# Decoder layer with experts: results scattered by token, empty slots passed over, wider embedding panels, small projection second

## Chip, cores and metric

One Trainium2 chip, one of its cores. The metric is the device time of one execution in microseconds (us); lower is better. All data are float32.

## What is computed

One layer over 512 tokens of width 2048:

```python
mix = hybrid_mixer(x, w_in, ...)          # projection, SSD heads, sparse attention, w_out
h   = layer_norm(ALPHA * x + mix)
# router: top-1 of 8 groups, then top-2 of its 4 experts (32 experts in all)
y   = (silu(xblk @ w_gate[e]) * (xblk @ w_up[e])) @ w_down[e]   # 2048x512, 2048x512, 512x2048
ffn = gate[0] * y[first expert] + gate[1] * y[second expert]
ple = sigmoid(h @ ple_gate_w) * (p @ ple_w)                     # 2048x2048, 256x2048
out = layer_norm(ALPHA * h + ffn + ple)
```

Every token goes to two experts, so there are 1024 pairs of token and expert. The indexer's key and weight columns and the 16 dt columns of `w_in` (96 columns together) form the small projection; its key columns get a layer norm of their own.

## The kernel before

**Projection** (`run_projection`). x arrives in four tiles of 128 tokens and is transposed on TensorE; ScalarE (ACT) makes the high part `xhi`, VectorE (DVE) the low part `xlo`. The weights come in panels of 512 columns, each in four chunks of 1 MB that are split in the same way into `whi` and `wlo` (`high`, `low`). TensorE runs three products per tile (high*high, high*low, low*high; L313). Ahead of the first panel stands the small projection: SyncE (SP) loads `wsm_raw` (96 columns) and the norm's gain and bias right behind x, ACT and DVE split them, and TensorE runs 48 matmuls (L291), transposes the result, and only then begins panel 0.

**Mix and router** (`run_mix`). Scan, output projection, layer norm, then the router on DVE as a chain of small operations. Every expert has a block of CAP = 64 slots; 15 more blocks exist for experts with more than 64 tokens. The table `slot_token` says which row of `scr.h1` a slot takes; a slot that nobody has taken holds token 0. `scr.yb` holds the results in order of slots; its 15 further blocks are cleared with `zeros` (L969), as nothing may write them. `slot_i` holds each token's two slots.

**Experts** (`run_moe`). 32 experts one after the other, written as 16 pairs. Of an expert, TensorE runs in this order: the hidden product (L1521, gate and up side by side on the two halves of its columns), transposes of the hidden rows (L1528), a part of the embedding product (L1632), transposes of the next expert's gathered rows (L1512), the down product (L1535). The embedding gate `ple_gate_w` is taken in 16 panels of 128 columns (`pg`, 1 MB), one per pair, half of its tokens in each expert; the small product with `ple_w` (L1638) is all in the second expert of the pair. SP issues all weight loads in one queue: per expert four chunks of gate and up (8 MB in all), then two of down (4 MB); a chunk's load waits for TensorE to be through with the same buffer in the expert before. The panel's load stands between the two in every second expert. GpSimd (POOL) gathers the next expert's rows with an indirect DMA (128 half rows of 4 KB, all 64 slots, taken or not) once DVE has copied the slots' indices (`token`). ACT evacuates the down product (L1725) and stores 64 rows in two DMAs (L1552).

**Result** (`run_result`). POOL gathers each token's two rows of `scr.yb` in 8 indirect DMAs of 1 MB (L1846); DVE adds them with their gates (L1866, L1870), then applies the last layer norm with gain and bias that TensorE has spread over the partitions (L1839).

## Time and profile before

| | us |
|---|---|
| median of 3 runs | 2107.03 |
| lowest and highest | 2106.89 and 2108.3 |
| profiled execution, its own time | 2111.74 |
| its span in the profile | 2110.0 |
| granted TensorE clock, mean over the span | 0.964 |
| moved by DMA, MB | 593.64 |
| busy: TensorE, DVE, ACT, POOL | 1929.8, 569.1, 468.0, 87.0 |

The busy figures are sums over three stages: projection (to about 750 us), mix and router (to 973 us), experts (to about 2052 us), and a short end. The profiled execution is 4.7 us above the median; 1.7 us of its time lie outside the span.

### The profile page before, as it was taken

How to read it: one execution, taken by the hardware profiler on the slowest of the kernel's cores; microseconds unless marked ns; L12 is line 12 of the kernel's file. 1: busy time of each engine (PE TensorE's matmuls, PEld its weight loads, DVE VectorE, ACT ScalarE, POOL GpSimd, SP SyncE). 2: the span in 40 equal slices, each digit the busy share in tenths (PEclk: the TensorE clock that was granted, in tenths of full speed). 3: DMA queues.
4: the chain of work that ended last, by engine and by line, in shares of the span. 5: the costliest groups of instructions: out<-in, count | busy, mean ns of one | idle time of the engine just before them, and what ended most of it. 6: DMA issues, size and time to landing. Idle time of an engine off the chain costs nothing. (4 is left out here: it accounts for less than half of the span.)

```text
span 2110.0 us, 26100 instructions
## 1 busy us (share of the span) xinstructions
PE 1929.8 (91%) x10159; PEld 1255.9 (60%) x10159; DVE 569.1 (27%) x1004; ACT 468.0 (22%) x753; POOL 87.0 (4%) x126
## 2 busy tenths in 40 slices
PE   6999999999999899986999999999899999989982
PEld 5877777877788686864554554545454454535440
DVE  3223335955564375653000000000000000000007
ACT  3222332233343454242110101011010110101013
POOL 0000000100000000000000000000000000000002
PEclk9999999999999999987999999999999999999995
DMA  6333333422233623775999999999999999999965
GB/s 215 120 110 109 111 117 111 161 99 99 92 127 126 233 100 121 203 280 216 379 424 415 421 422 427 421 422 422 421 427 422 422 422 423 426 422 421 422 283 239
DMA packets 163226, 593.64 MB, mean 281 GB/s; under 512 B 16708, under 2 KB 54256, under 8 KB 110960
## 3 DMA queue, kind: packets, MB, share of 16 engines
q1 hardware_dynamic: 143842, 524.39, 63.1%
q0 software_dynamic: 11408, 44.57, 5.5%
q10 hardware_dynamic: 7936, 24.15, 2.9%
q8 instruction: 24, 0.39, 0.1%
q14 instruction: 16, 0.13, 0.0%
HBM read 546.38 MB, written 46.69 MB: 281 GB/s over the span
## 5 line engine op out<-in xcount | busy, mean ns | idle before, releaser
L1521 PE MATMUL mbank<-gu,xT 128*64 128x512 f32 x2048 | 466.2, 608 | 52.0 <-DMA gu<-in_w_up 51.4
L1521 PEld LDWEIGHTS mbank<-gu,xT 128*64 128x64 f32 x2048 | 146.5, 140 | 365.9 <-issue 271.9
L313 PE MATMUL bank<-xhi,whi 128*128 128x512 f32 x704 | 283.4, 403 | 1.0 <-ACT head L472 1.0
L313 PE MATMUL bank<-xlo,whi 128*128 128x512 f32 x704 | 276.1, 392 | 0.0
L313 PE MATMUL bank<-xhi,wlo 128*128 128x512 f32 x704 | 275.5, 391 | 0.0
L1632 PE MATMUL mbank<-gain,hT 128*128 128x128 f32 x2048 | 233.9, 275 | 0.0
L1632 PEld LDWEIGHTS mbank<-gain,hT 128*128 128x128 f32 x2048 | 231.2, 192 | 0.0
L1535 PE MATMUL mbank<-dn,hid_sb 128*64 128x512 f32 x1024 | 226.8, 595 | 0.0
L1761 DVE TENSOR_TENSOR act_sig<-mbank,act_sig 128x256 f32<-128x256 f32 x32 | 13.6, 424 | 771.6 <-ACT act_sig L1714 771.6
L565 DVE TENSOR_TENSOR wlo<-raw,whi 128x2048 fp32r<-128x2048 f32 x53 | 121.5, 2292 | 187.0 <-ACT whi L425 186.8
L313 PEld LDWEIGHTS bank<-xhi,whi 128*128 128x128 f32 x704 | 133.0, 189 | 40.6 <-issue 14.2
L313 PEld LDWEIGHTS bank<-xlo,whi 128*128 128x128 f32 x704 | 132.8, 189 | 28.8
L1535 PEld LDWEIGHTS mbank<-dn,hid_sb 128*64 128x64 f32 x1024 | 70.7, 137 | 131.8 <-issue 127.9
L313 PEld LDWEIGHTS bank<-xhi,wlo 128*128 128x128 f32 x704 | 133.2, 189 | 25.8
L425 ACT ACTIVATE whi<-raw 128x2048 fp32r<-128x2048 f32 x53 | 101.5, 1914 | 165.7 <-PE bank L313 110.3
L1712 ACT ACTIVATE both_sb<-mbank 128x512 f32<-128x512 f32 x32 | 19.1, 597 | 493.9 <-PE mbank L1521 493.9
L1725 ACT ACTIVATE gain<-mbank 128x512 f32<-128x512 f32 x64 | 38.2, 597 | 186.5 <-PE mbank L1535 186.5
L1787 POOL DMA_INDIRECT xg<-scratch_h,token x33 | 31.0, 941 | 1134.8 <-DVE token L1541 1134.8
L1546 ACT ACTIVATE xT<-mbank 128x512 f32<-128x512 f32 x66 | 35.9, 595 | 159.2 <-PE mbank L1512 159.2
L999 PE MATMUL obank<-whi,att_hi 128*128 128x512 f32 x128 | 55.1, 431 | 9.6 <-DVEq L1310 9.6
L622 DVE SCALAR_TENSOR_TENSOR score<-relu,iws_pass,score 128x128 f32<-128x128 f32 (+3 forms) x64 | 35.3, 552 | 81.2 <-ACT relu L485 77.9
L999 PE MATMUL obank<-whi,ssd_hi 128*128 128x512 f32 x128 | 51.1, 399 | 3.5 <-DVE ssd_lo L1297 2.8
(311 smaller groups left out, 1846.8 us busy)
## 6 DMA issues: line engine op xcount, KB each, us to landing
dn<-in_w_down SPq DMA_DIRECT2D x64, 2048.0 KB, 12.6
gu<-in_w_gate SPq DMA_DIRECT2D x128, 1024.0 KB, 23.7
gu<-in_w_up SPq DMA_DIRECT2D x128, 1024.0 KB, 26.1
raw<-in_w_in SPq DMA_DIRECT2D x52, 1024.0 KB, 4.9
raw<-in_w_out SPq DMA_DIRECT2D x16, 1024.0 KB, 5.0
gain<-in_ple_gate_w SPq DMA_DIRECT2D x16, 1024.0 KB, 20.2
scratch_yb<-gain ACTq DMA_DIRECT2D x64, 256.0 KB, 6.9
scratch_yb<-zeros SPq DMA_DIRECT2D x15, 512.0 KB, 10.0
```

The costliest lines, as they stand in the source:

```text
L313: last = pe.matmul(acc[t][:], b[:, kk, cut], a[:, kt, :], start=first, stop=final)
L425: act.activation(whi[c % SPLIT_SLOTS][:], raw[:, c], ACT.Copy).then_inc(hi_ready, 1)
L565: dve.tensor_tensor(wlo[s][:], raw[:, c], whi[s][:].bitcast(FP32), ALU.subtract).then_inc(split_ready, 1)
L622: dve.scalar_tensor_tensor(out=score[q][:], in0=relu[:, n % 2, 0:width(q)], scalar=iws_pass[:, q, hh:hh + 1], in1=score[q][:], op0=ALU.mul ...
L999: last = pe.matmul(acc[t][:], a, b[:, kk, :], start=(not final and kk == 0 and j == 0), stop=(final and kk == KC - 1 and j == 2))
L1521: last = pe.matmul(hid[side * CAP:(side + 1) * CAP, :], xT[:, kt, :], gu[j][:, side, kk, :], start=(kt == 0), stop=(kt == DK - 1))
L1535: last = pe.matmul(down[b][half * CAP:(half + 1) * CAP, :], hid_sb[:, c * FC + f, :], dn[c][:, f, half * HW + b * PW:half * HW + (b + 1) * ...
L1546: act.activation(own, turn[half][:, :].rearrange("p (k h n) -> p h k n", h=2, n=CAP), ACT.Copy).then_inc(done, 1)
L1632: last = pe.matmul(gate_bank[:, t * UW:(t + 1) * UW], keep.hT[:, kt, t * P:(t + 1) * P], pg[:, kt, :], start=(kt == 0), stop=(kt == DK - 1))
L1712: act.activation(both_sb[:], hid[:], ACT.Copy).then_inc(hid_out, 1)
L1725: act.activation(y_out[i][:, b, :], down[b][:], ACT.Copy).then_inc(y_out_ready, 1)
L1787: pool.indirect_dma_start(out=xg[:], out_offset=None, in_=half_rows, in_offset=bass.IndirectOffsetOnAxis(ap=token[:, 0:1], axis=0)).then_i ...
```

## The change

- **Small projection second.** Its six loads go behind those of panel 0, its splitting between the chunks of panel 0, and its matmuls between panel 0 and panel 1.
- **Scatter by token.** The results go to `scr.yt`, 1024 rows in order of tokens, first choices ahead of second. After each expert POOL scatters the 128 half rows with an indirect DMA whose indices (`slot_pair`) DVE copies into `pair`. ACT no longer issues stores. The end reads `scr.yt` with 8 plain loads on SP in place of the gathers.
- **Empty slots passed over.** An empty slot now holds an index past the last row, and gather and scatter have a bound, so such an index is to be skipped. `xg` is cleared once on DVE ahead of the first gather. The clearing of the further blocks is gone, as is `slot_i`.
- **Panels of 256 columns.** The embedding gate is taken in 8 panels (2 MB) over four experts each, one tile of 128 tokens per expert, with its share of the `ple_w` product in every expert; `y_out` gets a place of its own, since the panel takes all of `gain`. DVE adds the embedding after each expert rather than each second.

```diff
--- before
+++ after
...
-                    if t == TT - 1:
-                        rows = w.rearrange("(k p) n -> p k n", p=P)
-                        sp.dma_start(wsm_raw[:, :, 0:ID + IH], rows[:, :, COL_IK:COL_IK + ID + IH]).then_inc(small_here, 16)
-                        sp.dma_start(wsm_raw[:, :, ID + IH:SMALL], rows[:, :, COL_DT:COL_DT + HEADS]).then_inc(small_here, 16)
-                        for half in range(2):
-                            sp.dma_start(gb[half * ID:(half + 1) * ID, 0:1], idx_g[0].rearrange("(n a) -> n a", a=1)).then_inc(small_here, 16)
-                            sp.dma_start(gb[half * ID:(half + 1) * ID, 1:2], idx_b[0].rearrange("(n a) -> n a", a=1)).then_inc(small_here, 16)
...
                 panel(0, COL_IQ, behind_x=True)
+                rows = w.rearrange("(k p) n -> p k n", p=P)
+                sp.dma_start(wsm_raw[:, :, 0:ID + IH], rows[:, :, COL_IK:COL_IK + ID + IH]).then_inc(small_here, 16)
+                sp.dma_start(wsm_raw[:, :, ID + IH:SMALL], rows[:, :, COL_DT:COL_DT + HEADS]).then_inc(small_here, 16)
+                for half in range(2):
+                    sp.dma_start(gb[half * ID:(half + 1) * ID, 0:1], idx_g[0].rearrange("(n a) -> n a", a=1)).then_inc(small_here, 16)
+                    sp.dma_start(gb[half * ID:(half + 1) * ID, 1:2], idx_b[0].rearrange("(n a) -> n a", a=1)).then_inc(small_here, 16)
...
-                pe.wait_ge(x_lo, N_SMALL_X)
-                pe.wait_ge(small_lo, 1)
...
+                def small_columns():
+                    pe.wait_ge(small_lo, 1)
...
+                pe.wait_ge(x_lo, N_SMALL_X)
+                steps(IQ[0], True)
+                small_columns()
+                with pe.Fori(1, IQ[1]) as i:
                     steps(IQ[0] + i, True)
...
                 high(0, 0)
+                high_next(1, IQ[0])
+                high_next(2, IQ[0])
+                act.wait_ge(small_here, 16 * 6)
+                act.activation(wsm_hi[:], wsm_raw[:], ACT.Copy).then_inc(small_hi, 1)
+                high_next(3, IQ[0])
+                high_next(0, IQ[0])
+                evacuate(IQ[0], behind=0)
...
-                body(IQ[0], behind=0)
...
                 low(0, 0)
+                low_next(1, IQ[0])
                 dve.wait_ge(skip_here, 16)
                 dve.tensor_copy(skip_rows[:].rearrange("i (h n) -> i h n", h=2),
                                 skip2[:].unsqueeze(2).broadcast_to((XT, 2, HD))).then_inc(skip_spread, 1)
+                low_next(2, IQ[0])
+                dve.wait_ge(small_hi, 1)
+                dve.tensor_tensor(wsm_lo[:], wsm_raw[:], wsm_hi[:].bitcast(FP32), ALU.subtract).then_inc(small_lo, 1)
+                low_next(3, IQ[0])
+                low_next(0, IQ[0])
...
-PAIRS = N_EXP // 2
-UW = D // PAIRS
+TURNS = N_EXP // TT
+UW = D // TURNS
...
-                sp.wait_ge(zeros_ready, 1)
-                for b in range(N_EXP, BLOCKS):
-                    sp.dma_start(scr.yb[b * CAP:(b + 1) * CAP, :].rearrange("r (b n) -> r b n", n=PW),
-                                 zeros[:].unsqueeze(1).broadcast_to((CAP, D // PW, PW))).then_inc(beyond_cleared, 16)
...
-                        dve.tensor_scalar(half_row[:], half_row[:], float(CAP), None, ALU.is_ge).then_inc(half_marked, 1)
+                        dve.tensor_scalar(half_row[:], half_row[:], float(CAP), float(4 * SEQ), ALU.is_ge, ALU.add).then_inc(half_marked, 1)
...
-                dve.tensor_scalar(keep.slot_token[:], turn[0][:, 0:BLOCKS], 2.0, half_row[:, 0:1], ALU.mult, ALU.add).then_inc(tokens_ready, 1)
+                link(dve.tensor_scalar(pair_row[:], turn[0][:, 0:BLOCKS], -2.0, half_row[:, 0:1], ALU.mult, ALU.add))
+                link(dve.tensor_scalar(late[:], pair_row[:], float(2 * SEQ), float(-2 * SEQ), ALU.is_ge, ALU.mult))
+                dve.tensor_tensor(keep.slot_token[:], pair_row[:], late[:], ALU.add).then_inc(tokens_ready, 1)
+                dve.tensor_copy(keep.slot_pair[:], pair_row[:]).then_inc(tokens_ready, 1)
...
-                link(dve.tensor_copy(slot_i[:], slot_f[:]))
...
-                iota(token_f[:], [[0, 2], [P, TT]], 0, 1)
+                iota(token_f[:], [[-SEQ, 2], [-P, TT]], 2 * SEQ, -1)
...
-        pg = keep.gain[:, 1, :].rearrange("p (k n) -> p k n", n=UW)
+        pg = keep.gain[:].rearrange("p a n -> p (a n)").rearrange("p (k n) -> p k n", n=UW)
         pw = sb("pw", [P, KP, UW])
-        sig_emb = sb("sig_emb", [P, TT, UW])
+        sig_emb = sb("sig_emb", [P, UW])
...
-        y_out = [keep.gain[:, 0, i * 2 * PW:(i + 1) * 2 * PW].rearrange("p (b n) -> p b n", n=PW) for i in range(2)]
-        token = sb("token", [2 * CAP, 1], I32)
-        half_rows = scr.h1.rearrange("t (h c) -> (t h) c", h=2)
+        y_out = [sb(f"y_out{i}", [2 * CAP, HW]) for i in range(2)]
...
-        def store(eng, i, block, done):
-
-            rows = scr.yb[bass.ds(block * CAP, CAP), :].rearrange("r (h b n) -> h r b n", h=2, n=PW)
-            for half in range(2):
-                eng.dma_start(rows[half], y_out[i][half * CAP:(half + 1) * CAP]).then_inc(done, 16)
+        def y_columns(i, b):
+            return y_out[i][:, b * PW:(b + 1) * PW]
...
-                with sp.Fori(0, PAIRS - 1) as n:
-                    gate_and_up(2 * n + 1)
-                    down_weights(2 * n + 1)
-                    gate_and_up(2 * n + 2)
-                    sp.wait_ge(emb_used, n + 1)
+                with sp.Fori(0, TURNS - 1) as n:
+                    for i in range(1, TT):
+                        gate_and_up(TT * n + i)
+                        down_weights(TT * n + i)
+                    gate_and_up(TT * n + TT)
+                    sp.wait_ge(emb_used, TT * (n + 1))
                     embedding(n + 1)
-                    down_weights(2 * n + 2)
-                gate_and_up(N_EXP - 1)
-                down_weights(N_EXP - 1)
+                    down_weights(TT * n + TT)
+                for i in range(1, TT):
+                    gate_and_up(N_EXP - TT + i)
...
-                def embedding(n, half):
-                    if half == 0:
+                def embedding(n, t):
+                    if t == 0:
                         pe.wait_ge(emb_here, 32 * (n + 1))
-                        pe.wait_ge(emb_done, n + 1)
-                    for t in range(half * TT // 2, (half + 1) * TT // 2):
-                        for kt in range(DK):
-                            last = pe.matmul(gate_bank[:, t * UW:(t + 1) * UW], keep.hT[:, kt, t * P:(t + 1) * P], pg[:, kt, :],
-                                             start=(kt == 0), stop=(kt == DK - 1))
-                    if half:
-                        last.then_inc(gate_ready, 1)
-                        for t in range(TT):
-                            for kt in range(KP):
-                                last = pe.matmul(emb_bank[:, t * UW:(t + 1) * UW], pT[:, kt, t * P:(t + 1) * P], pw[:, kt, :],
-                                                 start=(kt == 0), stop=(kt == KP - 1))
-                        last.then_inc(emb_used, 1)
-
-                with pe.Fori(0, PAIRS) as n:
-                    for i in range(2):
-                        e = 2 * n + i
+                    pe.wait_ge(emb_done, TT * n + t + 1)
+                    for kt in range(DK):
+                        last = pe.matmul(gate_bank[:, 0:UW], keep.hT[:, kt, t * P:(t + 1) * P], pg[:, kt, :],
+                                         start=(kt == 0), stop=(kt == DK - 1))
+                    last.then_inc(gate_ready, 1)
+                    for kt in range(KP):
+                        last = pe.matmul(emb_bank[:, 0:UW], pT[:, kt, t * P:(t + 1) * P], pw[:, kt, :],
+                                         start=(kt == 0), stop=(kt == KP - 1))
+                    last.then_inc(emb_used, 1)
+
+                with pe.Fori(0, TURNS) as n:
+                    for i in range(TT):
+                        e = TT * n + i
...
+                        act.wait_ge(gate_ready, e + 1)
+                        act.activation(sig_emb[:], gate_bank[:, 0:UW], ACT.Sigmoid).then_inc(emb_sig, 1)
...
-                        act.wait_ge(y_stored[i], STORED * (n + 1))
+                        if i >= 2 or not isinstance(n, int):
+                            act.wait_ge(y_stored[i % 2], STORED * (TT // 2 * n + i // 2))
                         for b in range(DN_BANKS):
                             act.wait_ge(down_ready, DN_BANKS * e + b + 1)
-                            act.activation(y_out[i][:, b, :], down[b][:], ACT.Copy).then_inc(y_out_ready, 1)
-                        act.wait_ge(y_out_ready, DN_BANKS * (e + 2))
-                        act.sem_inc(mpassed_act, 1)
-                        store(act, i, e, y_stored[i])
+                            act.activation(y_columns(i % 2, b), down[b][:], ACT.Copy).then_inc(y_out_ready, 1)
+
+                turn_of(0)
+                with act.Fori(1, TURNS) as n:
+                    turn_of(n)
...
+                dve.memset(xg[:], 0.0).then_inc(xg_cleared, 1)
...
+                        dve.wait_ge(emb_sig, e + 1)
+                        dve.wait_ge(emb_used, e + 1)
+                        dve.tensor_tensor(sig_emb[:], emb_bank[:, 0:UW], sig_emb[:], ALU.mult).then_inc(emb_step, 1)
+                        dve.wait_ge(emb_step, e + 1)
+                        here = keep.h[:, i, bass.ds(n * UW, UW)]
+                        dve.scalar_tensor_tensor(out=here, in0=here, scalar=ALPHA, in1=sig_emb[:],
+                                                 op0=ALU.mult, op1=ALU.add).then_inc(emb_done, 1)
+
+                        dve.wait_ge(y_out_ready, DN_BANKS * (e + 1) + 1)
+                        pair_copy(dve, e, i % 2, pair_ready)
...
-                                            in_offset=bass.IndirectOffsetOnAxis(ap=token[:, 0:1], axis=0)).then_inc(done, 16)
+                                            in_offset=bass.IndirectOffsetOnAxis(ap=token[:, 0:1], axis=0),
+                                            bounds_check=2 * SEQ - 1, oob_is_err=False).then_inc(done, 16)
+
+                def scatter(i, done):
+                    pool.sem_inc(mpassed_pool, 1)
+                    pool.indirect_dma_start(out=half_pairs, out_offset=bass.IndirectOffsetOnAxis(ap=pair[i][:, 0:1], axis=0),
+                                            in_=y_out[i][:], in_offset=None,
+                                            bounds_check=4 * SEQ - 1, oob_is_err=False).then_inc(done, 16)
                 pool.wait_ge(token_ready, 1)
+                pool.wait_ge(xg_cleared, 1)
                 gather(x_here)
-                with pool.Fori(0, N_EXP) as e:
-
-                    pool.wait_ge(token_ready, 1 + e + 1)
-                    gather(x_here)
+                with pool.Fori(0, N_EXP // 2) as n:
+                    for i in range(2):
+                        e = 2 * n + i
+
+                        pool.wait_ge(token_ready, 1 + e + 1)
+                        gather(x_here)
+                        pool.wait_ge(pair_ready, e + 1)
+                        pool.wait_ge(y_out_ready, DN_BANKS * (e + 2))
+                        scatter(i, y_stored[i])
...
                 for t in range(TT):
+                    for n in range(2):
+                        pairs_of = scr.yt[n * SEQ + t * P:n * SEQ + (t + 1) * P, :]
+                        sp.dma_start(y[n][:, t, :], pairs_of).then_inc(y_here[n][t], 16)
...
-            @block.gpsimd
-            def _(pool):
-                for t in range(TT):
-                    for n in range(2):
-                        pool.indirect_dma_start(out=y[n][:, t, :], out_offset=None, in_=scr.yb,
-                                                in_offset=bass.IndirectOffsetOnAxis(ap=keep.slot_i[:, n, t:t + 1], axis=0)).then_inc(y_here[n][t], 16)
...
-    scr.yb = scratch("yb", [BLOCKS * CAP, D])
+    scr.yt = scratch("yt", [2 * SEQ, D])
```

## Rows read from the trace of the kernel before

**Rows 1.** The page: busy tenths of the span in 40 slices.
```profile
PE   6999999999999899986999999999899999989982
...
DMA  6333333422233623775999999999999999999965
```

**Rows 2.** DMA issues by line: how many, KB each, median us from issue to landing.
```profile
gain<-in_ple_gate_w SPq DMA_DIRECT2D x16, 1024.0 KB, 20.2
scratch_yb<-gain ACTq DMA_DIRECT2D x64, 256.0 KB, 6.9
scratch_yb<-zeros SPq DMA_DIRECT2D x15, 512.0 KB, 10.0
...
xg<-scratch_h,token POOLq DMA_INDIRECT x33, 8.2
```

**Rows 3.** SP's loads of embedding panels (min/median/max ns, first to last start).
```profile
L1591 SPq FUSED_REGOPS  x15: 37/37/37, 1039.6 to 1976.0; - x15
```

**Rows 4.** Stretches: us, busy of PE, PEld, DVE, ACT, POOL, PEclk, DMA share, GB/s.
```profile
1240.30:1307.10 66.80, 61.03 (x362) 32.07 (x360) 3.34 (x8) 7.12 (x13) 1.88 (x2) 1.00 1.02 423
1252.00:1256.00 4.00, 4.00 (x20) 1.25 (x18) 0.00 (x0) 0.00 (x0) 0.00 (x0) 1.00 1.07 355
1260.00:1264.00 4.00, 4.00 (x38) 4.00 (x38) 0.61 (x2) 0.00 (x0) 0.00 (x0) 1.00 1.01 426
```

**Rows 5.** What TensorE waited for, 1100 to 2040 us (total, times, longest).
```profile
PE mbank L1521 <- DMA gu<-in_w_up: 51.4, 35, 2.8
```

**Rows 6.** Timeline of one expert: start us, us, engine, line, operation.
```profile
1205.77 0.60 ACT L1725 ACTIVATE gain<-mbank 128x512 f32<-128x512 f32 x1 [4.71 <-PE mbank L1535]
...
1227.15 7.31 PE L1632 MATMUL mbank<-gain,hT 128*128 128x128 f32 x64
...
1234.30 1.95 PE L1638 MATMUL mbank<-pw,pT 128*128 128x128 f32 x16
...
1236.08 1.12 PE L1512 MATMUL mbank<-ident,xg 128*128 128x128 f32 x8
...
1244.05 13.90 PE L1521 MATMUL mbank<-gu,xT 128*64 128x512 f32 x64
```

**Rows 7.** Timeline of the kernel's first 28 us.
```profile
14.09 5.53 ACT L416 ACTIVATE xhi<-bank 128x512 fp32r<-128x512 f32 x11 [0.26 <-PE bank L284]
14.72 6.67 DVE L555 TENSOR_TENSOR xlo<-bank,xhi 128x512 fp32r<-128x512 f32 x11 [0.16 <-ACT xhi L416]
...
25.18 0.71 PE L291 MATMUL bank<-xhi,wsm_hi 128*96 128x512 f32 x1 [6.67 <-DVE wsm_lo L559]
...
25.66 1.91 ACT L425 ACTIVATE whi<-raw 128x2048 fp32r<-128x2048 f32 x1 [2.43 <-DMA raw<-in_w_in]
...
27.61 2.29 DVE L565 TENSOR_TENSOR wlo<-raw,whi 128x2048 fp32r<-128x2048 f32 x1 [2.58 <-ACT whi L425]
```

**Rows 8.** Timeline of the change from routing to experts.
```profile
970.29 0.17 DVE L1433 CAST slot_i<-slot_f 128x8 int32<-128x8 f32 x1
...
974.37 1.05 POOL L1787 DMA_INDIRECT xg<-scratch_h,token  x1 [131.01 <-DVE token L1541]
...
980.67 1.95 PE L1512 MATMUL mbank<-ident,xg 128*128 128x128 f32 x8 [12.20 <-DMA xg<-scratch_h,token]
```

**Rows 9.** Timeline of SP, 820 to 940 us.
```profile
867.33 33.86 SPq L969 DMA_DIRECT2D scratch_yb<-zeros  x15
```

**Rows 10.** A stretch among them, columns as in Rows 4.
```profile
880.00:890.00 10.00, 10.00 (x49) 8.20 (x48) 3.67 (x3) 3.09 (x4) 0.00 (x0) 1.00 0.96 208
```

**Rows 11.** Timeline of the end: last store, gathers, sums.
```profile
2052.45 1.13 ACTq L1552 DMA_DIRECT2D scratch_yb<-gain  x2
...
2062.57 14.01 PE L1839 MATMUL fwide<-gain,ones 1*128 1x512 f32 x16 [11.02 <-DMA gain<-in_ln_b]
...
2075.01 2.35 DVE L1870 SCALAR_TENSOR_TENSOR h<-fy,gate,h 128x2048 f32<-128x2048 f32 x1 [0.17 <-DMA fy<-scratch_yb,slot_i]
...
2077.35 2.34 DVE L1878 SCALAR_TENSOR_TENSOR h<-h,foff,fwide 128x2048 f32<-128x2048 f32 x1
```

More of the change, by code:

```diff
@@ L1706, in _, with turn_of @@
                     x_from_psum(act, half, x_out)
[L1707 to L1709 removed]
+                def turn_of(n):
+                    for i in range(TT):
+                        e = TT * n + i
                         act.wait_ge(gu_used, GU_CHUNKS * (e + 1))
```

88 lines of the change are left out of this document (35 added, 53 removed).

## Prediction

> **What bounds the kernel.** First the page's picture of the span: TensorE is at 9 tenths from early on, and from the 20th slice DMA is at 9 as well [rows 1]. Two resources full at once need to be told apart. The waits of the expert stage do that: TensorE waited 51.4 us in 35 pieces for the up weights and for little else [rows 5]. A whole pair of experts shows the same: DMA share 1.02 at 423 GB/s, TensorE busy 61.03 of 66.80 us [rows 4]. So the transfers set the pace there, with TensorE some 5 us a pair behind them. The pair's length comes from SP's panel loads: 15 issues from 1039.6 to 1976.0 are 14 steps of 66.9 us [rows 3]. Outside this stage DMA is at 1 to 3 tenths for long and TensorE sets the pace [rows 1].
>
> What a pair moves: 24 weight pieces are 25.17 MB, two gathers and four stores 1.05 MB each way (64 slots of 8 KB, twice), a panel with its `ple_w` part 1.18 MB: 28.4 MB, in 66.9 us 425 GB/s. That is the rate of the rows, so bytes removed here are time removed, at 426 GB/s [rows 4].
>
> **Empty slots.** Routing the reference's own inputs puts 22 to 45 tokens on each expert, 1024 in all, on 2048 slots; none overflows, which fits the 33 gathers [rows 2]. Half of all gathered and stored rows are empty. The stage is bound by transfers from the second expert on. In it lie some 30 gathers and 31 stores of 0.524 MB, 32.0 MB together, and a last gather (block 32) that is all empty.
>
> How much of them is saved is not simply half, because 16 engines share a transfer and a weight chunk has landed only when the fullest of them is through. The filled slots are always the low ones. Bounds: dealt out one by one, every engine saves 0.5. Dealt out eight neighbouring slots at a time, the engine with slots 0 to 7 saves 0. Four low slots together with the four that lie 32 above lie between: over the 32 counts that engine still moves 167 of its 256 rows, so 0.35 is saved. The trace does not show the dealing. I take 0.43, between the two finer dealings, as the profile's busy shares of DMA give no sign of uneven engines: 0.43 x 32.0 MB / 426 GB/s = -32.3 us (-37.6 at 0.5, -26.3 at 0.35, 0 at 0), and -1.2 us for the empty last gather.
>
> **Panels.** Before, 15 panels are loaded inside the stage (17.7 MB), after it 7 of double size (16.5 MB), since the first, now double, comes while routing and first gather leave DMA room. 1.18 MB less is -2.8 us. The panel's rows are 512 bytes before and 1 KB after. The rate falls from 426 to 355 GB/s in the 4 us with the panel [rows 4], 0.28 MB or 0.67 us a panel, 10.0 us in 15. If the loss goes by rows it halves per byte: 14 x 0.33 = 4.7 us, so -5.3 us. Bounds: -0.7 us if it goes by bytes, -10 if it vanishes. I take the middle one, as a loss that appears with short rows is nearest to a cost per row. The Trainium skill (DMA: Bandwidth & Descriptors, Specifications) puts the line-rate threshold at 512 bytes; by that rule there would be no loss before and none to win, and the total would come out 5.3 us higher. The 355 beside 426 GB/s speaks against it.
>
> TensorE: 64 matmul records of 128 columns take 7.31 us an expert [rows 6]. The hidden product streams 512 columns at 13.90 us per 64 records, two side by side, so 32 records of 256 columns take about 6.95 us. It isn't the bound, so this is hidden, as is ACT's and DVE's extra pair of operations per expert. At the very end it is not: after the last weights the 32nd expert runs alone, and its 7.31 + 1.95 us [rows 6] become 6.95 + about 0.9. That is -1.4 us, taken as -1.5.
>
> The 2 MB panel sits in the queue ahead of the down weights of every fourth expert and lands 5.5 us behind the last gate-and-up chunk. TensorE needs it about 5 us behind (one chunk's matmuls, a quarter of 13.90, and the transposes): under 1 us of waiting in 7 experts, covered because the transfers go on meanwhile. Without that cover it costs 7 us in all.
>
> **New waits.** DVE now waits for the first evacuated bank of an expert before it copies `pair`, and the next `token` copy and gather queue behind it; POOL's scatter waits for both banks. The bank is out at 1206.4, the gathered rows are wanted by the transposes at 1236.1 [rows 6], and a gather lands 8.2 us after issue [rows 2]: some 20 us are spare even with two 1 us issues. Cost 0. ACT loses its two store issues (1.1 us an expert), hidden as well. The `emb_used` wait of SP stands once per four experts, with gate and up chunks (8 MB, 20 us) already queued ahead of it: 0.
>
> **From routing to experts.** The DVE chain ends in the first gather, with TensorE idle till 980.67 [rows 8]. Two linked operations and one cast come, one cast (0.17 us and its gap) goes: about +0.6 us. Clearing `xg` (128 x 1024) is not in the trace: between 0 and 1.2 us, half of the 2.35 us that DVE takes for 128 x 2048 with two inputs [rows 11]. It overlaps in part what POOL needs between the copied indices and its issue. The gather has half the rows, but a panel of twice the size runs beside it. Together +1.3 us (0 to +2.5).
>
> **Clearing** (15 x 0.5 MB): it runs from 867 to 901 while TensorE is busy 10.00 of 10 us at a DMA share of 0.96 [rows 9, 10]. The down weights behind it are first used after 1000. Removing it: 0.
>
> **Small projection second.** TensorE starts at 25.18, behind six small loads and two splits [rows 7]. After the change it waits for `xlo` (14.72 + 6.67 = 21.39) and chunk 0: ACT is free at 19.62, high part 1.91 to 21.5, low part 2.29 to 23.9 [rows 7]. The 1 MB chunk itself now queues right behind x: 5 MB at 426 GB/s take 12.3 us from the first issue, which I expect to be in time. So -1.3 us (0 if chunk 0 comes late). The 48 matmuls and their transposes are only moved. The six loads pass behind panel 0 and ahead of the parameter rows and panel 1, which are used from about 70 us on. The split of panel 1's chunk 1 comes after the small results and has about 4 us to spare; if not, that is a stall of as much as it is late.
>
> **The end.** The last store is issued at 2052.45 and lands 6.9 us later [rows 2, 11]; the scatter starts 1 us later on POOL and takes about as long as a gather with half the rows: -0.5 us (-2 to +1.5). Plain loads then replace gathers. Both rows of tile 1 are there at 2075.01; 4 MB at 426 GB/s take 9.9 us from about 2061, with the way to the first byte some 2 us less than now. But scaling (2077.35) also needs the spread gain, ready at 2062.57 + 14.01 = 2076.58 [rows 11], so only -0.7 us.
>
> **Sum:** -32.3 - 1.2 - 2.8 - 5.3 - 1.5 + 1.3 - 1.3 - 0.5 - 0.7 = -44.3 us. The profiled execution's 2111.7 becomes 2067.4; it is 4.7 above the median, so the median goes from 2107.0 to 2062.7.
>
> **Rivals.**
> - *Uneven dealing, 0.35 saved.* The counts above give it; nothing in the trace speaks against it. Term 26.3 in place of 32.3: 2068.7. The Trainium skill (DMA: Bandwidth & Descriptors, The descriptor swizzle) gives this very dealing, four partitions and the four 32 above, for a full transfer of 128 partitions; whether an indirect one with skipped rows follows it no trace here shows.
> - *Rows not saved.* The skip is only marked on landing, or one engine keeps its eight low slots. For it speaks only that no row shows a skip. The first two terms go (-33.5), or 1.2 of them stays: 2095 to 2096. That is the change not doing its main work; the rest still makes it faster.
> - *TensorE becomes the bound.* It is busy 61.0 us a pair before and about 60 after, plus its own turns; transfers fall to about 64. It decides only if over 5 us a pair are saved, and then holds the time at about 2050.
> - *Slower: the gather comes late.* If bounds make an indirect DMA long, or scatter and gather queue up on POOL, TensorE waits before L1512 in all 32 experts. The spare 20 us must be used up first. To eat the 44 us, 1.4 us per expert beyond that are needed, so a gather landing some 30 us after issue in place of 8.2. At 32 us it costs 3.4 x 32 = 109 us, and the time is 2127. Against it: about 1 us per issue [rows 8] and 8.2 to landing [rows 2].
>
> **How the numbers follow.** Chances: the forecast (0.40 to 0.5 saved, any small terms) 0.42; uneven dealing 0.28; rows not saved 0.13; TensorE bound or a larger panel gain, 2045 to 2055, 0.07; slower 0.06; the rest, 2070 to 2090 by a start or a wait that I mis-sized, 0.04. The forecast's own range is 2056 to 2068: 0.5 saved gives 2057, the panel term moves it by 5. The range for 8 in 10 takes in uneven dealing with a panel gain of nothing (2073) and most of the rest: 2050 to 2088. It leaves out rows not saved and slower. 0.2% is 4 us, about what a measurement tells from no change. Faster 0.92; same 0.03 (rows not saved together with a late gather of a few us); slower 0.05.
>
> **What would show it.** Bytes on the page: 593.6 MB fall by 9 (gathers), 8.4 (stores) and 8 (clearing), to about 568. A pair's length: 64.2 us, twice over in a turn of four experts; 63.8 if dealt one by one, 64.5 if uneven, with the DMA share then below 1.02. L1632's successor near 7 us. First L313 near 23.9. If the pair stays at 66 the rows are not saved; if TensorE waits for `xg`, the slower rival holds. Wrong would make it, above all: a skip that costs like a copy.

## The result and the profile after

| | median us | runs | against before (95% interval) |
|---|---|---|---|
| before, same chip | 2106.96 | 4 | |
| changed | 2085.72 | 4 (2084.43 to 2088.32) | 0.9896 (0.9885 to 0.9908) |

The change makes the kernel 21 us faster (1.0%), within the range forecast but less than half of the 44 us. The profiled execution of the changed kernel spans 2083.3 us, 26.7 less than that of before. Only some 21 of them are the change: the profile of before is 4.7 us over its median, and part of the lead arises around 400 to 680 us, in code that is the same in both.

The page of the changed kernel: DMA's busy tenths, packets, the two queues, and two kinds of issue.

```profile
DMA  6333333432333632445999999999999999999965
...
DMA packets 139952, 568.55 MB, mean 273 GB/s; under 512 B 19925, under 2 KB 39041, under 8 KB 87681
...
q1 hardware_dynamic: 122226, 524.91, 63.7%
q0 software_dynamic: 14864, 35.68, 4.7%
...
gain<-in_ple_gate_w SPq DMA_DIRECT2D x8, 2048.0 KB, 20.2
fy<-scratch_yt SPq DMA_DIRECT2D x8, 1024.0 KB, 12.4
```

593.6 MB have become 568.6: the 25 MB that the forecast took away are gone. So the skip does what it says. Where did the time go, then? A turn of four experts, and the 4 us around one panel's load (stretch, busy of PE, PEld, DVE, ACT, POOL, PEclk, DMA share, GB/s):

```profile
1357.20:1490.10 132.90, 123.58 (x579) 60.34 (x578) 8.07 (x25) 14.59 (x28) 8.09 (x8) 0.99 1.01 414
1236.00:1240.00 4.00, 4.00 (x20) 1.29 (x18) 0.00 (x0) 0.00 (x0) 0.00 (x0) 1.00 1.02 390
1240.00:1244.00 4.00, 3.12 (x16) 0.92 (x14) 0.00 (x0) 0.00 (x0) 0.00 (x0) 1.00 1.11 353
1244.00:1248.00 4.00, 1.85 (x10) 0.57 (x6) 0.85 (x2) 0.98 (x2) 0.00 (x0) 1.00 1.05 388
1252.00:1256.00 4.00, 4.00 (x21) 3.51 (x20) 0.00 (x0) 0.02 (x1) 0.00 (x0) 1.00 1.01 420
```

This answers [rows 4]. The turn takes 132.9 us where the forecast had twice 64.2. The DMA share is still 1.01, but the rate is 414 GB/s in place of 423, and even away from the panel it is 420 where it was 426. Fewer bytes, moved more slowly. What TensorE waited for:

```profile
PE mbank L1524 <- DMA gu<-in_w_up: 27.0, 25, 2.6
...
PE mbank L1637 <- DMA pw<-in_ple_w: 11.0, 6, 2.2
```

27.0 us for weights, where it was 51.4 [rows 5], and 11.0 us in 6 pieces for `pw`, the last load of the wide panel.

The start, the change from routing to experts, and the end, from timelines of the changed kernel:

```profile
20.76 2.29 DVE L567 TENSOR_TENSOR wlo<-raw,whi 128x2048 fp32r<-128x2048 f32 x1
...
23.16 0.76 PE L312 MATMUL bank<-xhi,whi 128*128 128x512 f32 x1 [5.06 <-issue]
```

```profile
963.59 0.19 DVE L1429 TENSOR_SCALAR late<-pair_row 128x47 f32<-128x47 f32 x1
...
968.70 0.91 DVE L1753 MEMSET xg<- 128x1024 f32 x1 [0.16 <-issue]
970.56 1.13 POOL L1790 DMA_INDIRECT xg<-scratch_h,token  x1 [132.48 <-DVE xg L1753]
...
977.53 1.95 PE L1515 MATMUL mbank<-ident,xg 128*128 128x128 f32 x8 [14.36 <-DMA xg<-scratch_h,token]
```

```profile
2025.00 0.60 ACT L1726 ACTIVATE y_out<-mbank 128x512 f32<-128x512 f32 x1 [1.06 <-PE mbank L1538]
2026.48 1.00 POOL L1796 DMA_INDIRECT scratch_yt<-y_out,pair  x1 [28.51 <-ACT y_out L1726]
2034.45 0.31 SPq L1846 DMA_DIRECT2D gain<-in_ln_g  x1
...
2036.57 0.50 PEld L1862 LDWEIGHTS fwide<-gain,ones 1*128 1x128 f32 x2 [12.50 <-DMA gain<-in_ln_b]
...
2048.04 2.35 DVE L1886 SCALAR_TENSOR_TENSOR h<-fy,gate,h 128x2048 f32<-128x2048 f32 x1 [0.20 <-DMA fy<-scratch_yt]
...
2050.62 2.35 DVE L1894 SCALAR_TENSOR_TENSOR h<-h,foff,fwide 128x2048 f32<-128x2048 f32 x1 [0.17 <-PE fwide L1862]
```

TensorE's first product moved from 25.18 [rows 7] to 23.16. From the first of the routing's last operations to the transposes it is 977.53 - 963.29 (L1428, just ahead of the row shown) = 14.2 us, and was 12.1; the clearing takes 0.91 us and the gather 7.0 from issue to the transposes [rows 8]. The stage from first transposes to last evacuated bank fell from 1070.9 to 1047.5 us. From that bank to the span's end it is 58.3 us, as before: the scatter is issued 1.5 us after the bank and the next block starts 8 us later, and scaling (L1894) waits for the spread gain until 2050.6 [rows 11].

### The profile page after: what moved, and what is told of

Same layout as the page of the kernel before. It is cut to its first block and busy times, and to the rows that moved or that the text cites. A ratio compares the mean times of both kernels' runs of the same rounds, so it can differ in the third digit from the quotient of the medians.

```text
span 2083.3 us, 23601 instructions
## 1 busy us (share of the span) xinstructions
PE 1913.8 (92%) x9007; PEld 1215.4 (58%) x9007; DVE 581.0 (28%) x1071; ACT 470.8 (23%) x769; POOL 109.2 (5%) x149
## 5 line engine op out<-in xcount | busy, mean ns | idle before, releaser
L1524 PE MATMUL mbank<-gu,xT 128*64 128x512 f32 x2048 | 459.8, 603 | 27.6 <-DMA gu<-in_w_up 27.0
L1637 PE MATMUL mbank<-gain,hT 128*128 128x256 f32 x1024 | 230.3, 384 | 11.0 <-DMA pw<-in_ple_w 11.0
L1637 PEld LDWEIGHTS mbank<-gain,hT 128*128 128x128 f32 x1024 | 194.4, 192 | 38.2 <-DMA pw<-in_ple_w 12.4
L312 PEld LDWEIGHTS bank<-xhi,whi 128*128 128x128 f32 x704 | 132.9, 189 | 45.8 <-issue 19.5
L1796 POOL DMA_INDIRECT scratch_yt<-y_out,pair x32 | 32.2, 1008 | 972.6 <-ACT y_out L1726 972.6
L1726 ACT ACTIVATE y_out<-mbank 128x512 f32<-128x512 f32 x64 | 38.2, 597 | 186.6 <-PE mbank L1538 186.6
L1766 DVE TENSOR_TENSOR sig_emb<-mbank,sig_emb 128x256 f32<-128x256 f32 x32 | 13.6, 425 | 225.3 <-PE mbank L1641 225.3
L1717 ACT ACTIVATE sig_emb<-mbank 128x256 f32<-128x256 f32 x32 | 12.3, 384 | 224.8 <-PE mbank L1637 224.8
L1548 DVE COPY pair<-slot_pair 128x1 int32 x32 | 4.9, 154 | 190.9 <-ACT y_out L1726 190.9
```

The source lines that it names most:

```text
L312: last = pe.matmul(acc[t][:], b[:, kk, cut], a[:, kt, :], start=first, stop=final)
L1524: last = pe.matmul(hid[side * CAP:(side + 1) * CAP, :], xT[:, kt, :], gu[j][:, side, kk, :], start=(kt == 0), stop=(kt == DK - 1))
L1637: last = pe.matmul(gate_bank[:, 0:UW], keep.hT[:, kt, t * P:(t + 1) * P], pg[:, kt, :], start=(kt == 0), stop=(kt == DK - 1))
L1726: act.activation(y_columns(i % 2, b), down[b][:], ACT.Copy).then_inc(y_out_ready, 1)
L1796: pool.indirect_dma_start(out=half_pairs, out_offset=bass.IndirectOffsetOnAxis(ap=pair[i][:, 0:1], axis=0), in_=y_out[i][:], in_offset=Non ...
```

## The experiments

Eighteen kernels, each timed in turns with the kernel before on the same chip; "against the changed kernel" is worked out from the ratios to before, times 2107. A difference of two such ratios is uncertain by about 4 us, so one below that is told from nothing only where a second pair of runs shows it too.

| kernel | median us | ratio to before (95%) |
|---|---|---|
| deal_even | 2082.52 | 0.9875 (0.9858 to 0.9891) |
| deal_packed | 2110.94 | 1.0016 (1.0006 to 1.0025) |
| panels_alone | 2101.39 | 0.9968 (0.9957 to 0.9980) |
| panels_narrow | 2093.72 | 0.9934 (0.9918 to 0.9951) |
| skip_gather | 2090.33 | 0.9916 (0.9899 to 0.9932) |
| store_pool | 2113.76 | 1.0025 (1.0015 to 1.0034) |
| gather_all | 2100.63 | 0.9968 (0.9955 to 0.9980) |
| proj_alone | 2106.49 | 0.9987 (0.9977 to 0.9996) |
| tall_yt | 2086.06 | 0.9895 (0.9879 to 0.9912) |
| slots_wide | 2084.18 | 0.9889 (0.9872 to 0.9905) |
| scatter_all | 2099.64 | 0.9960 (0.9948 to 0.9973) |
| gather_spread | 2107.30 | 0.9995 (0.9986 to 1.0005) |
| aligned | 2074.74 | 0.9843 (0.9825 to 0.9861) |
| shifted | 2128.65 | 1.0099 (1.0082 to 1.0116) |
| aligned_even | 2065.77 | 0.9804 (0.9788 to 0.9821) |
| slots_wide_even | 2081.04 | 0.9878 (0.9861 to 0.9894) |
| shifted_128 | 2129.44 | 1.0097 (1.0080 to 1.0113) |
| shifted_64 | 2128.63 | 1.0094 (1.0078 to 1.0111) |

### How the rows are dealt to the engines

```diff
-                iota(places[:], [[1, CAP]], -CAP, 0)
+                iota(places[:], [[32, 2], [1, 8], [8, 4]], -CAP, 0)    # deal_even
+                iota(places[:], [[4, 2], [8, 8], [1, 4]], -CAP, 0)     # deal_packed
```

deal_even: 

> The changed kernel, with the filled slots of each block dealt over the table's rows in another order: of every 32 rows, row 4a+b holds the token of rank a+8b (a 0 to 7, b 0 to 3). Theory 1 (an engine owns four rows and the four 32 above, and the fullest sets the pace): the fullest engine's half rows fall from 167 to 140 or so of 256, which is 0.1 of 24 MB in the 23 experts that are bound by transfers, so 5 to 6 us less than the changed kernel (2080), and the rate in a turn rises from about 415 towards 420 GB/s. Theory 2 (rows are dealt one by one, and the lost gain is elsewhere): within 1.5 us of the changed kernel.

deal_packed: 

> The changed kernel with the opposite dealing: rows 4a to 4a+3 and the four 32 above hold the tokens of rank 8a to 8a+7. Theory 1: the engine with ranks 0 to 7 moves all its 256 half rows, nothing is saved there, so 0.35 of 24 MB more than the changed kernel: 20 us or somewhat more (2105 to 2110), and a DMA share clearly below 1 with fewer GB/s. Theory 2: no difference (within 1.5 us).

The packed dealing is 25 us over the changed kernel (ratios 1.0016 and 0.9896), the even one 4 us under it. Same bytes, same instructions, only other rows empty. By the counts of the 32 experts the fullest engine moves 167 of its 256 half rows as dealt in the changed kernel, 142 dealt evenly and all 256 packed. If each engine owned every 16th partition, packed and even dealing would cost the same, 14 of 256 rows more than the natural one; if it owned eight neighbouring ones, packing would change nothing. So an engine owns four neighbouring partitions and the four 32 above, and the fullest engine sets the pace. The packets and queue 1 (the weights) of the packed kernel from 1300 to 1900 us:

```profile
DMA packets 44832, 243.67 MB, mean 406 GB/s; under 512 B 5879, under 2 KB 15095, under 8 KB 17389
...
q1 hardware_dynamic: 39648, 234.26, 94.9%
```

The expected lower DMA share does not show in the mean of this stretch, which is 0.99. It shows in the 4 us with the fewest bytes around a panel's load. In this order: deal_packed, the changed kernel, aligned, and aligned_even (columns as above; the last two are explained below, and aligned_even alone of the four is dealt evenly):

```profile
1516.00:1520.00 4.00, 4.00 (x20) 1.15 (x16) 0.00 (x0) 0.00 (x0) 0.00 (x0) 1.00 0.58 233
...
1506.00:1510.00 4.00, 3.72 (x20) 1.06 (x16) 0.00 (x0) 0.00 (x0) 0.00 (x0) 1.00 0.62 215
...
1504.00:1508.00 4.00, 4.00 (x22) 1.38 (x20) 0.00 (x0) 0.00 (x0) 0.00 (x0) 1.00 0.67 204
...
1496.00:1500.00 4.00, 4.00 (x22) 1.30 (x20) 0.00 (x0) 0.00 (x0) 0.00 (x0) 1.00 1.06 381
```

Packed or in the natural order, a third of the engines' time and more is idle there, dealt evenly none of it. Why the idle time gathers at the panel, no run takes apart.

This is the dealing that the Trainium skill gives (DMA: Bandwidth & Descriptors, The descriptor swizzle); these two runs show that an indirect DMA with skipped rows follows it.

### The panels

panels_alone is the kernel before with the panel's edits, panels_narrow the changed kernel without them. The first lines of those edits:

```diff
-PAIRS = N_EXP // 2
-UW = D // PAIRS
+TURNS = N_EXP // TT
+UW = D // TURNS
...
-                def embedding(n, half):
-                    if half == 0:
+                def embedding(n, t):
+                    if t == 0:
```

panels_alone: 

> The kernel before with the panels of 256 columns alone (one tile of tokens per expert), results stored by slot and all slots gathered as before. Theory A (the panel's loss goes by bytes, the wide panel brings only one 1 MB load less inside the stage and a shorter last expert): 4 us less than before. Theory B (the loss goes by rows, as the prediction took it): 9 to 10 us less. Theory C (one 2 MB load per four experts is a lump that the buffers cannot spread, as the lengths of the experts 30.8, 30.8, 31, 39 us suggest): 0 to 10 us more than before.

panels_narrow: 

> The changed kernel with panels of 128 columns as before (two tiles of tokens per expert, a 1 MB panel for every second expert). Theory A: 4 us more than the changed kernel (2090). Theory B: 9 to 10 us more (2095). Theory C: faster than the changed kernel, by as much as three of four experts at TensorE's own 30.8 us leave unused, up to 12 us (2074).

Alone the panels bring 7 us (4 to 9 by the interval), in place 8. That lies between theories A and B; C is out. Around a wide panel in panels_alone (columns as above):

```profile
1246.00:1250.00 4.00, 3.14 (x16) 0.91 (x14) 0.00 (x0) 0.00 (x0) 0.00 (x0) 1.00 1.04 385
1250.00:1254.00 4.00, 3.30 (x18) 0.99 (x14) 0.00 (x0) 0.60 (x1) 0.00 (x0) 1.00 1.09 404
...
1258.00:1262.00 4.00, 4.00 (x20) 3.53 (x19) 0.00 (x0) 0.00 (x0) 0.00 (x0) 1.00 1.01 426
```

(426 - 385) x 4 + (426 - 404) x 4 us are 0.25 MB lost for 2 MB, where before 0.28 MB were lost for 1 MB [rows 4]: the loss goes by rows, as forecast. The packets of these traces say the same: from 1300 to 1900 us one of 512 bytes took 27 ns in the mean (before), one of 1 KB 46 ns (panels_alone), one of 8 KB, a weight row, 309 ns in both. So 512 bytes more cost 19 ns, and some 8 ns of each packet go by the row (8 and 16 x 19 are 312, near the 309); that is an estimate from these means.

In the changed kernel the same sum over its three stretches, against 420, is 0.52 MB, and around the next panel but one (1498 to 1514) it is 1.3 MB. aligned, with its tiles put right (below), loses as much there, against 426: 1.3 MB. aligned_even loses 0.3. So the gain on the rows is eaten by the dealing of the rows, and not by dearer packets. Those show away from the panel, in the 420 that were 426.

### Gather, scatter, queue, memory

```diff
+                 bounds_check=2 * SEQ - 1, oob_is_err=False   # skip_gather: in the gather of before
...
-                        store(act, i, e, y_stored[i])         # store_pool
+                        store(pool, i, e, y_stored[i])
...
-    scr.yt = scratch("yt", [2 * SEQ, D])
+    scr.yt = scratch("yt", [BLOCKS * CAP, D])[0:2 * SEQ]      # tall_yt
...
-    scr.h1 = scratch("h1", [SEQ, D])                          # gather_all: empty slots gather this row more
+    scr.h1 = scratch("h1", [SEQ + 1, D])
-                bounds_check=2 * SEQ - 1, oob_is_err=False
+                bounds_check=2 * SEQ + 1, oob_is_err=False
...
+                spare = (pair_row >= 4 * SEQ) * own_row       # scatter_all: own_row is twice the partition
+                slot_pair = pair_row + spare                  # yt has P rows more, the bound is 4 * SEQ + 255
...
+                spare = (wanted >= 2 * SEQ) * own_row         # gather_spread: own_row is 2 * partition - 2 * SEQ
+                slot_token = wanted + spare                   # an empty slot gathers the token of its own number
```

The last two are shortened to what they compute, each is a few small operations on DVE. gather_all and scatter_all stand in the changed kernel and take one of the two skips away, tall_yt stands there too; skip_gather, gather_spread and store_pool stand in the kernel before. proj_alone is the kernel before with the first ten hunks of the change (the small projection) and nothing else; slots_wide is the kernel before with those ten, the panels and the skip in the gather, which leaves the stores by slots as they were.

skip_gather: 

> The kernel before in which the gather alone passes the empty slots over (an empty slot holds an index past the last row, xg is cleared once ahead of the first gather); stores, panels and projection as before. The dealing runs leave some 13 us of the changed kernel unexplained: what is saved in bytes on the fullest engine (0.35 of gathers and stores) should give 23 us and more, the kernel gives 11. Theory S (the skip itself is cheap, the cost is in the scatter): 28 gathers of 0.524 MB at 0.35 are 12 us less, 1 to 2 of them lost at the start to the clearing: 10 us less than before. Theory K (a skipped row costs time of its own, as a small packet): 3 to 5 us less than before.

gather_all: 

> The changed kernel in which the gather copies a row for every empty slot too (a 513th row of the scratch, written once), while the scatter still passes them over. Theory S: 11 to 12 us more than the changed kernel. Theory K: 3 to 5 us more.

scatter_all: 

> The changed kernel in which the scatter writes a row for every empty slot too, each to a row of its own past the results, while the gather still passes them over. If a row skipped in the scatter saves what a row skipped in the gather does: 12 to 15 us more than the changed kernel. If the skipped rows of the scatter save little (a small write in place of a large one): under 4 us more.

gather_spread: 

> The kernel before with one difference: an empty slot gathers a row of its own (row p of the tokens for slot p) rather than all of them row 0. The skip in the gather brought 17.6 us where 12 were expected from the fullest engine's bytes. Theory R (a thousand reads of one and the same row are slower than reads of different rows): 3 to 6 us less than before. Else no change, or 0.5 us more for the two added operations of the router.

The skip in the gather is worth 17.7 us in the kernel before and 15 in the changed one, the skip in the scatter 13.5. Theory K is out. The 12 expected for the gather left out three gathers and the last one: 0.35 of 31 gathers and all of the wholly empty last one are 14.6. A skipped row is no full transfer: the changed trace has 2890 packets of 4 bytes in queue 0 from 1300 to 1900 us, where the gathers of before, with nothing skipped, have 288; that is about one for each skipped row, and one takes 9 ns where a full half row takes 159 to 161. Reading one row a thousand times costs nothing to speak of (gather_spread is 1 us under before, its interval holds 1).

store_pool: 

> The kernel before with its stores by slot issued by GpSimd as plain DMAs instead of by ScalarE, same rows and bytes. Theory S1 (a store through GpSimd's queue costs the weights' transfers more than one through ScalarE's): 8 to 13 us more than before. Theory S2 (it is the scattering to rows of the tokens, or the skip, not the queue): within 2 us of before.

proj_alone: 

> The kernel before with the small projection second and nothing else changed. The profile of the changed kernel has TensorE's first product at 23.16 instead of 25.18: 2 us less than before. If the remaining 3.2 us by which that profile is ahead at the router belong to this edit too: 5 us less. I hold them for the clock of the one execution: 2.

tall_yt: 

> The changed kernel with one line changed: its scratch for the results is allocated with the 3008 rows that scratch_yb had (24.6 MB), though only the first 1024 are used. All kernels with the short scratch move the weights at 1% more of DMA share per MB (queue 1: 97% for 239 MB in 600 us) than those with the long one (94% for 235 MB), even the one whose gather copies every row. Theory M (the shorter allocation shifts where buffers lie in memory, and that costs the weights' transfers 1%): queue 1 falls to the ratio of before and the time falls by 6 to 9 us (2078). Theory N (the scatter's writes themselves slow the weights' transfers): no change, within 1.5 us.

slots_wide: 

> The kernel before with the skip in the gather, the wide panels and the small projection second, but with its results stored by slot through ScalarE and gathered at the end, as before. So it differs from the changed kernel by the scatter alone. By the sum of the three runs (17.6, 7 and 1.5 us) it is 26 us under before, 5 us under the changed kernel, if the edits add up. If TensorE's own time becomes the limit of three of four experts: some 3 us of that are lost and it is 2 us under the changed kernel.

GpSimd's queue costs 5 us, which is neither of the two theories, and not in the expert stage: from the first to the last hidden product (`both_sb`) it is 1034.3 us, and 1034.2 before. The difference arises at the end, where the last store lands later (SP goes on at 2064.5 in place of 2060.5). The small projection second brings 2.7 us by the ratio (0.8 to 4.8), 1.5 by the medians. tall_yt changes nothing, so theory M is out. slots_wide, all edits but the scatter, is as fast as the changed kernel (1.5 us under it, less than the uncertainty), though it stores twice the rows. So something worth 13 to 15 us came with the scatter that was neither its queue, nor its skip, nor the scratch tensor.

### Where the SBUF tiles start

`slot_pair` takes 188 bytes of every partition (192 with rounding) where `slot_i` took 32, and it is allocated ahead of all large tiles.
```diff
+        keep.pad = sb("pad", [P, 24])      # aligned, aligned_even: 96 bytes in the changed kernel
+        keep.pad = sb("pad", [P, 40])      # shifted: 160 bytes in the kernel before (128, 64 in the others)
         keep.over_info, keep.slot_token = sb("over_info", ...), sb("slot_token", ...)
```

aligned: 

> The changed kernel with 96 bytes of unused padding per partition ahead of the large SBUF tiles, so that they start at multiples of 256 bytes again as in the kernel before; in the changed kernel they start 160 bytes past one. Theory A (start of the tiles): 10 to 14 us less than the changed kernel (2072 to 2076), queue 1's share per MB back from 0.405 to 0.398. Theory B (the scatter's writes or its queue cost it): no change, within 1.5 us.

shifted: 

> The kernel before with 160 bytes of unused padding per partition at the same place and nothing else changed, so its large tiles lie as those of the changed kernel. Theory A: 10 to 14 us more than before (2118 to 2121), in the expert stage above all. Theory B: no change.

aligned is 11 us under the changed kernel, shifted 21 us over before, by 160 unused bytes. The 10 to 14 expected held for aligned; shifted costs more than expected. Its stage from the first to the last `both_sb` takes 1053.0 us (1034.2 before), so the cost lies in the experts. The changed kernel has half as many panel rows and more experts at TensorE's own pace, which fits its smaller cost; no run takes the two apart. Packets and queue 1 from 1300 to 1900 us, of before:

```profile
DMA packets 56727, 253.70 MB, mean 423 GB/s; under 512 B 4016, under 2 KB 24752, under 8 KB 29360
...
q1 hardware_dynamic: 51255, 234.82, 94.2%
```

of shifted, which moves the same data in the same packets:

```profile
DMA packets 55939, 248.42 MB, mean 414 GB/s; under 512 B 3920, under 2 KB 24656, under 8 KB 29168
...
q1 hardware_dynamic: 50595, 229.94, 94.9%
```

of the changed kernel, of aligned, and of panels_alone:

```profile
DMA packets 45973, 248.68 MB, mean 414 GB/s; under 512 B 5949, under 2 KB 15689, under 8 KB 17985
...
q1 hardware_dynamic: 40787, 239.26, 96.9%
```

```profile
DMA packets 48102, 251.63 MB, mean 419 GB/s; under 512 B 6140, under 2 KB 17612, under 8 KB 20032
...
q1 hardware_dynamic: 42630, 241.71, 96.5%
```

```profile
DMA packets 45395, 255.20 MB, mean 425 GB/s; under 512 B 3876, under 2 KB 13092, under 8 KB 17700
...
q1 hardware_dynamic: 39923, 236.33, 93.8%
```

Read share by MB of queue 1: 0.401% in before and 0.413% in shifted (same packets, 3% dearer); 0.405 in the changed kernel, 0.399 in aligned, 0.397 in panels_alone (wide panels). The total is always near 1.01, so the share alone shows nothing; the bytes beside it do: 423 and 414 GB/s, 414 and 419. The packets themselves, mean ns of one from 1300 to 1900 us:

| packet | before | shifted |
|---|---|---|
| 8 KB, weights written to `gu` and `dn` | 309 | 314 |
| 512 bytes, panel written to `gain` | 27 | 32 |
| 4 KB, rows gathered into `xg` | 159 | 162 |
| 4 KB, results read from `gain` and stored | 159 | 159 |

What is written to a tile off the boundary costs 3 to 5 ns a packet more, whether it is long or short; what is read from one costs nothing more in the mean.

shifted_128: 

> The kernel before with 128 bytes of unused padding per partition ahead of its large tiles, which then start 128 bytes past a multiple of 256. Theory 256 (a packet of a multiple of 256 bytes that doesn't start at such a boundary takes one piece more; by the Trainium skill's DMA: Bandwidth & Descriptors, How a descriptor splits into AXI transactions): as much as with 160 bytes, 21 us more than before. Theory 64 (only starts off 64 bytes are dear): no change.

shifted_64: 

> The same with 64 bytes of padding. Theory 256: 21 us more than before. Theory 64: no change. If 128 bytes are free and 64 are not, the boundary is 128.

All three distances cost the same 20 to 21 us, and aligned, whose tiles lie 256 bytes behind those of before, is fast: what counts is the multiple of 256 bytes. The Trainium skill (DMA: Bandwidth & Descriptors, How a descriptor splits into AXI transactions) states that the first transaction of a descriptor that does not start at a 256 byte boundary starts at the boundary below; for a size in multiples of 256 bytes that makes one transaction more. The extra 5 ns, the same for 512 bytes and for 8 KB and the same total at 64, 128 and 160 bytes, agree with one piece more a packet; that it is this piece is argued, not shown. The page states its rule of what is read; in these traces the written side pays (27 to 32 ns) and the side that is read does not (159 and 159 ns), and the measurement decides.

aligned_even: 

> aligned together with deal_even. If the engines' dealing and the start of the tiles add up: 4 us less than aligned. If TensorE at 30.8 us an expert has become the limit of three experts in four: 0 to 2 us less.

slots_wide_even: 

> slots_wide (results by slot through ScalarE, large tiles at multiples of 256 bytes) with the even dealing: only the gather gains from the dealing, half of the 4 us, so about 2082. aligned should then beat slots_wide by what the scatter's skip saves less TensorE's limit: 6 to 10 us.

In slots_wide_even the table's rows are dealt anew but the end still reads scratch_yb by the old slots, so it sums other rows; its time stands for the transfers. aligned_even is 41 us under before and 19 under the changed kernel: the fastest version, with two lines changed in the changed kernel. The dealing brings 8 us there, more than the 4 expected (both times uncertain by 4 to 5); in slots_wide, where the gather alone gains, 2. First and last `both_sb` of the 32 experts, in aligned_even:

```profile
L1713 ACT ACTIVATE both_sb<-mbank x32: 597/597/598, 996.7 to 1988.6; 128x512 f32<-128x512 f32 x32
```

and in the changed kernel:

```profile
L1713 ACT ACTIVATE both_sb<-mbank x32: 597/597/598, 996.3 to 2007.9; 128x512 f32<-128x512 f32 x32
```

991.9 us against 1011.6 for 31 experts. TensorE's own time is 30.8 us an expert; in aligned_even 25 of the 31 steps are within 0.1 us of that, and the expert with the panel takes 35 to 39. What TensorE waits for there:

```profile
PE mbank L1524 <- DMA gu<-in_w_up: 21.0, 13, 2.4
PE mbank L1531 <- ACT both_sb L1713: 19.5, 28, 0.7
```

## Why the prediction was wrong

- **What bounds the kernel: right.** Transfers set the pace. The pair's length was read too short: 66.9 us is a mean that takes in a first step of 62.3 us, TensorE's own pace; the other 13 steps are 67.2. It entered no term.
- **Bytes removed are time removed, at 426 GB/s: the step that failed.** The bytes fell as forecast, the rate fell too, from 423 to 414 GB/s. I costed `slot_pair` as one small cast on DVE and nothing for its place in SBUF. Its 160 bytes put every large tile off the 256 byte boundary and cost 11 us in the changed kernel (aligned), 21 in the kernel before (shifted). That is about half of the missing 23 us. 3 to 5 ns more a packet, written to tiles off the boundary, are what the traces show of it. Some 7 us of the 23 are neither this nor the dealing below.
- **Skip: right in mechanism, the size was that of the rival.** Rows skipped save their traffic (28.7 us for the two skips with 33.5 forecast). Uneven dealing, 0.35 with the filled slots low, is what the chip does: the packed dealing costs 25 us where 26.3 were worked out for none saved. My argument for 0.43, that the busy shares of DMA give no sign of uneven engines, was void: nothing was skipped in the kernel before, so its engines were equally full however the rows are dealt. Where rows are skipped the sign is there, 0.62 around a panel. So 5 of the missing us lie here; aligned_even gets them back (142 of 256 rows are 0.445 saved, near the 0.43).
- **Panels: right in kind, a little large.** 7 to 8 us with 9.6 forecast; the loss of the rows themselves goes by rows (0.25 MB for 2 MB), and in the changed kernel that of the uneven dealing comes on top.
- **TensorE as the bound: it sets in earlier than I wrote.** I compared means over a pair, but many single experts without a panel run at TensorE's 30.8 us while the one with it takes longer, 38 to 40 us in the changed kernel. There those at 30.8 us are the first five and 8 of the later 17, in aligned all of the first eight and 15 of the later 17. This is a part of the rest, and of what the even dealing and the alignment could still bring; no run takes it apart from the other parts.
- **New waits: right for the gather, too small for the panel.** TensorE never waited for gathered rows. The wide panel came late by up to 2.2 us in 6 experts, 11.0 us in all, where I had under 1 us each; in panels_alone it is 6.4 us in 6, in aligned_even 4.0 in 3. So much of the lateness seems to come with the tiles' start and the dealing. How much of it the transfers covered is not shown.
- **From routing to experts:** +1.3 forecast, +2.1 measured; the clearing delays the gather by its full 0.91 us, and the gather with half the rows lands no sooner beside a panel of 2 MB.
- **Small projection: right** (-1.3; -1.5 to -2.7, and -2.0 at TensorE's first product).
- **End:** -1.2 forecast, 0 measured. The scatter starts later and lands no sooner than the store did.
- **Clearing at nothing:** no run takes it alone.
- **The slower rival's sum** does not come out: 2063 and 109 are 2172, not 2127. Nothing else was worked out from it.

Of the two rivals for a smaller gain, "rows not saved" is refuted, "uneven dealing" shown. The mechanism that decided, the start of the tiles, was none of the rivals. With it put right, aligned (0.9843, 33 us) lies 5 us short of the uneven dealing's 38, and aligned_even comes within 3 us of the forecast sum.

## What to carry to other kernels

When a change adds or grows a small buffer, look at where the large tiles start afterwards; in a stage bound by DMA keep the targets of the large transfers on multiples of 256 bytes, small buffers behind them or padded. When rows are skipped in a transfer, deal the remaining ones over the engines, for the fullest engine sets the time. A DMA share near 1 says that the engines are taken, not that they move what they could: read it beside the GB/s. And read both in short stretches: a mean of 0.99 held stretches of 0.58.

## What the runs showed of the hardware that was not expected

- Large SBUF tiles that start 64, 128 or 160 bytes past a multiple of 256: 1.0099, 1.0097 and 1.0094 of the time, 3% more queue time per MB. Packets written to them take 3 to 5 ns more (8 KB 309 to 314, 512 bytes 27 to 32), packets read from them no more (159 and 159).
- An indirect DMA with skipped rows: 128 rows dealt in fours with the fours 32 above; the same bytes took 25 us more with the filled rows all in the same engines' fours and 4 less with them spread (8 less with the tiles aligned).
- A skipped row is not nothing: packets under 512 B from 1300 to 1900 us rose from 4016 to 5949 while 9.5 MB of rows vanished. It leaves a packet of 4 bytes that takes 9 ns, where a row of 4 KB takes 159 to 161.
- Uneven engines hide in a mean: DMA share 0.58 (packed) and 0.62 (changed) in 4 us around a panel, 1.06 with the even dealing; 0.99 to 1.02 over 600 us.
